# Attention values with the probabilities as the stationary operand and 65 columns of values moving, on eight cores

## The edit

The operands of the values matmul change places. For each of the 8 heads the 128x128 block of PT becomes the stationary operand and the 65 columns of values move, so a unit has 8 matmuls of 65 columns in place of 2 of 512. The accumulator is query-major (128 queries by 4 heads x 65 in each of two banks), opened by one matmul of a zero row over 260 columns. The step outT and its 8 transposes are gone; a vector step, `combine`, works for all 8 heads in one go on the copy in SBUF. The planner charges 0.245 us for the values of a unit (0.432 before), so the order of TensorE changes in the whole stage. Cut to its core:

```diff
@@ -1444,9 +1444,10 @@
     vv2 = sb("vv2", [128, 256], F32, st)
     m8 = sb("m8", [128, 24], F32, st)
     rsc = sb("rsc", [128, 16], F32, st)
-    rsb = sb("rsb", [128, 16], F32, st)
-    osb = [[sb("osb%d_%d" % (w, g), [65, 512], F32, st) for g in range(2)] for w in range(2)]
-    otmp = sb("otmp", [128, 4, 64], F32, st)
+    rsb = sb("rsb", [128, 24], F32, st)
+    osb = [sb("osb%d" % w, [128, 8, 65], F32, st) for w in range(2)]
+    otmp = sb("otmp", [128, 8, 64], F32, st)
+    zrow = sb("zrow", [1, 260], BF16, st)
     Vflat = m.Vsel[:].rearrange("p a g d -> p (a g d)")
     cols, modcol, ones = m.cols, m.modcol, m.ones
     wld, acc, gab = sb("wld", [128, 512], F32, st), sb("acc", [128, 512], F32, st), sb("gab", [128, 512], F32, st)
...
@@ -1523,6 +1524,7 @@
     MOD0 = 3
 
     UA, UB, UC, AHEAD, LATE, FAR = 0, 0.86, 0.6, 0.3, 0.15, 1.5
+    VALUES = 0.245
 
     def plan():
 
...
@@ -1608,26 +1608,29 @@
                     choice = "V"
                 elif behind and p_ready <= pe and pe + c <= slack:
                     choice = "P"
-                elif v_ready <= pe and pe + 0.432 <= latest:
+                elif v_ready <= pe and pe + VALUES <= latest:
                     choice = "V"
                 elif p_ready <= pe and pe + c <= latest and not ahead:
                     choice = "P"
-                elif v_ready <= p_ready and max(pe, v_ready) + 0.432 <= latest:
+                elif v_ready <= p_ready and max(pe, v_ready) + VALUES <= latest:
                     choice = "V"
                 elif max(pe, p_ready) + c <= latest and not ahead:
                     choice = "P"
-                elif max(pe, v_ready) + 0.432 <= latest:
+                elif max(pe, v_ready) + VALUES <= latest:
                     choice = "V"
                 else:
                     break
                 if choice == "V":
-                    pe = max(pe, v_ready) + 0.432
+                    pe = max(pe, v_ready) + VALUES
                     slot[m].append(("values", nv))
                     if vu in (len(SEL[vk]) - 1, NU[vk] - 1):
                         w = 1 if vu == NU[vk] - 1 else 0
-                        dve = max(dve, pe + 0.25) + 1.5
+                        dve = max(dve, pe + 0.25) + 0.9
                         osb_end[vk, w] = dve
                         vec.append(("out", vk, w))
+                        dve += 2.2
+                        rel["comb", vk, w] = dve
+                        vec.append(("comb", vk, w))
                     nv += 1
                     if nv == NUN:
                         break
@@ -1651,13 +1654,13 @@
         for n in range(nv, NUN):
             slot[NUN - 1].append(("values", n))
             if TILE[n] == (NOWN - 1, len(SEL[-1]) - 1):
-                vec.append(("out", NOWN - 1, 0))
+                vec += [("out", NOWN - 1, 0), ("comb", NOWN - 1, 0)]
         if nv < NUN:
-            vec.append(("out", NOWN - 1, 1))
+            vec += [("out", NOWN - 1, 1), ("comb", NOWN - 1, 1)]
         return slot, before, vec
 
-    LAST = [("outT", NOWN - 1, 0), ("outT", NOWN - 1, 1), ("mixT", NOWN - 1, 0)]
-    USES = {"chunk": (0, 1), "outT": (0, 1), "mixT": (0,)}
+    LAST = [("mixT", NOWN - 1, 0)]
+    USES = {"chunk": (0, 1), "mixT": (0,)}
 
     def uses(s):
         return USES.get(s[0]) or (s[2] % 2,)
...
@@ -1703,7 +1706,7 @@
     def sp_gates(e, k):
         i, p = ORDER[k], k % 2
         if k >= 2:
-            e.wait_ge(f_rel, FI["outT", k - 2, 1] + 1)
+            e.wait_ge(v_at, 2 * (k - 1))
         e.dma_start(out=gates[p][:], in_=m.g_scr[i, :, :]).then_inc(d_lb[p], 16)
 
     def sp_store(e, k):
@@ -1781,11 +1784,15 @@
                 e.wait_ge(v_osb, 2 * (2 * k + w) - 1 + g)
             if w == 0:
                 o = (s_ * 2 + g) * 66
-                lv = Vflat[:, o:o + 128]
+                rv = Vflat[:, o:o + 65]
             else:
-                o = idx * 132 + g * 66
-                lv = vwb[p][:].rearrange("p a d -> p (a d)")[:, o:o + 128]
-            mm = e.matmul(OB[g], lhsT=lv, rhs=PT[n % NPT][:, g * 512:(g + 1) * 512], start=(idx == 0), stop=(idx == nb - 1))
+                rv = vwb[p][:, idx, g * 66:g * 66 + 65]
+            if idx == 0:
+                e.matmul(OB[g][:, 0:260], lhsT=zrow[:, 0:128], rhs=zrow[:, :], start=True, stop=False)
+            for r in range(4):
+                h = 4 * g + r
+                mm = e.matmul(OB[g][:, r * 65:(r + 1) * 65], lhsT=PT[n % NPT][:, h * 128:(h + 1) * 128], rhs=rv,
+                              start=False, stop=(idx == nb - 1 and r == 3))
         mm.then_inc(p_o, 1)
 
     def pe_chunk(e, k, n, g):
@@ -1818,16 +1825,9 @@
         ka = mask_blocks(k, n)[j]
         return e.matmul(bank(n)[:, (ka % 4) * 128:(ka % 4 + 1) * 128], lhsT=mb[:, ka, :], rhs=identb[:], start=True, stop=True)
 
-    def pe_outT(e, k, n, j):
-        if j == 0:
-            e.wait_ge(v_osb, 2 * (2 * k + n + 1))
-        g, r = j // 4, j % 4
-        return e.transpose(out=bank(g)[:, r * 65:(r + 1) * 65], in_=osb[n][g][0:65, r * 128:(r + 1) * 128], identity=ident[0:65, 0:65])
-
     def pe_mixT(e, k, j):
         if j == 0:
-            e.wait_ge(f_rel, FI["outT", k, 1] + 1)
-            e.wait_ge(v_at, 4 * (k + 1))
+            e.wait_ge(v_at, 2 * (k + 1))
         return e.transpose(out=bank(0)[:, j * 128:(j + 1) * 128],
                            in_=attn[k % 2][:, 2 * j:2 * j + 2, :].rearrange("p h d -> p (h d)"), identity=ident[:])
 
...
@@ -1889,12 +1888,13 @@
                     pe_piece(e, *s[1:])
         e.wait_ge(a_e, NUN)
         e.wait_ge(g_wo, 16)
-        for i, s in enumerate(LAST):
-            pe_step(e, s)
-            if i < 2:
-                e.wait_ge(m.ff_tile[i], tile_landed(i))
-                for hf in range(2):
-                    project(e, m, i, hf)
+        for i in range(2):
+            e.wait_ge(m.ff_tile[i], tile_landed(i))
+            for hf in range(2):
+                project(e, m, i, hf)
+            if i == 0:
+                for s in LAST:
+                    pe_step(e, s)
 
 
     def act_chunk(e, step):
@@ -1954,6 +1954,7 @@
             e.tensor_tensor(out=m.Woutb[:, k, hf * 512:(hf + 1) * 512], in0=wld[:], in1=gab[:], op=ALU.mult).then_inc(g_wo, 1)
 
     def pool(e):
+        e.memset(zrow[:], 0.0).then_inc(g_z, 1)
         for g in range(2):
             zero_mq(e, g).then_inc(g_z, 1)
         for g in range(2):
@@ -1996,9 +1997,26 @@
             last = U0[k] + (len(SEL[k]) if w == 0 else NU[k])
             e.wait_ge(p_o, last)
             if k >= 1:
-                e.wait_ge(p_f, FI["outT", k - 1, w] + 1)
+                e.wait_ge(v_at, 2 * (k - 1) + w + 1)
             for g in range(2):
-                e.tensor_copy(out=osb[w][g][0:65, :], in_=OB[g][0:65, :]).then_inc(v_osb, 1)
+                e.tensor_copy(out=osb[w][:, 4 * g:4 * g + 4, :].rearrange("p r d -> p (r d)"), in_=OB[g][:, 0:260]).then_inc(v_osb, 1)
+
+        def combine(k, w):
+
+            p, ov = k % 2, osb[w]
+            gv = gates[p][:, :].rearrange("p (h b) -> p h b", b=3)[:, :, 1 + w]
+            e.wait_ge(v_osb, 2 * (2 * k + w + 1))
+            own(e.tensor_scalar(out=rsb[:, 0:8], in0=ov[:, :, 64], scalar1=1e-30, scalar2=None, op0=ALU.max))
+            after_own()
+            own(e.reciprocal(out=rsb[:, 8:16], in_=rsb[:, 0:8]))
+            after_own()
+            own(e.tensor_tensor(out=rsb[:, 16:24], in0=rsb[:, 8:16], in1=gv, op=ALU.mult))
+            after_own()
+            if 2 * k + w > 0:
+                e.wait_ge(v_at, 2 * k + w)
+            own(e.tensor_tensor(out=otmp[:], in0=ov[:, :, 0:64], in1=rsb[:, 16:24].unsqueeze(2).broadcast_to([128, 8, 64]), op=ALU.mult))
+            after_own()
+            e.tensor_tensor(out=attn[p][:], in0=attn[p][:], in1=otmp[:], op=ALU.add).then_inc(v_at, 1)
 
         def step(s):
             what, k, n = s
@@ -2065,31 +2083,6 @@
                         dst = MQ[p][g][a:a + 32, ka:ka + cnt, :].rearrange("p c (r q) -> p c r q", r=4)
                         ins = e.tensor_copy(out=dst, in_=src.unsqueeze(2).broadcast_to([32, cnt, 4, 128]))
                 ins.then_inc(f_rel, 1)
-            if what == "outT":
-                f = FI[s]
-                e.wait_ge(p_f, f + 1)
-                for g in range(2):
-                    ov = bank(g)[:, 0:260].rearrange("p (r d) -> p r d", d=65)
-                    gv = gates[p][:, 12 * g:12 * g + 12].rearrange("p (r b) -> p r b", b=3)[:, :, 1 + n]
-                    after_own()
-                    own(e.tensor_scalar(out=rsb[:, 0:4], in0=ov[:, :, 64], scalar1=1e-30, scalar2=None, op0=ALU.max))
-                    after_own()
-                    own(e.reciprocal(out=rsb[:, 4:8], in_=rsb[:, 0:4]))
-                    after_own()
-                    own(e.tensor_tensor(out=rsb[:, 8:12], in0=rsb[:, 4:8], in1=gv, op=ALU.mult))
-                    after_own()
-                    if 2 * k + n + g > 0:
-                        e.wait_ge(v_at, 2 * (2 * k + n) + g)
```

(29 more changed lines are left out.)

## The computation

```python
s_s = jnp.where(ok_s[:, :, None], s_s, NEG_INF)
p_s = jax.nn.softmax(s_s.reshape(B, N_KV, GQA_GROUP, Q_BLOCK, n_top * SEL_BLOCK), axis=-1)
p_s = p_s.reshape(s_s.shape)
o_s = jnp.einsum('bgrtnl,bgtnld->btgrd', p_s.astype(v_g.dtype), v_g)
...
s_w = jnp.where(ok_w, s_w, NEG_INF)
p_w = jax.nn.softmax(s_w, axis=-1)
o_w = jnp.einsum('bgrtk,bkgd->btgrd', p_w.astype(v_w.dtype), v_w)

return gblk[..., 0:1] * o_c + gblk[..., 1:2] * o_s + gblk[..., 2:3] * o_w
```

## Where the time went without the edit

| what | value |
|---|---|
| time, median of 3 runs | 2725.92 us (2725.05 to 2728.32) |
| span of the profiled execution, slowest core (core 2) | 2723.4 us |
| TensorE matmul busy | 2393.8 us, 88% |
| TensorE weight load busy | 1096.4 us, 40% |
| ScalarE busy | 1742.5 us, 64% |
| VectorE busy | 1196.5 us, 44% |
| attention stage, from the first to the last exponential | about 797 to 2178 us |
| mean granted TensorE clock of the cores | 0.941 to 0.946 |

### One profiled run, no edit

One profiled execution on the slowest core, in us unless ns is written; L12 is line 12 of the kernel. 1 busy time (PEld: TensorE's weight loads), 2 busy tenths in 40 slices (PEclk: granted clock), 3 DMA queues, 4 the chain that ended last, 5 costly groups with the idle time before them and its releaser, 6 DMA issues. The chain is left out here.

```text
span 2723.4 us, 46366 instructions; the slowest of 8 cores (2708.9 to 2723.4 us)
## 1 busy us (share of the span) xinstructions
PE 2393.8 (88%) x13416; PEld 1096.4 (40%) x13416; DVE 1196.5 (44%) x2651; ACT 1742.5 (64%) x2572; POOL 530.3 (19%) x441
## 2 busy tenths in 40 slices
PE   2588888887956899999999999999988779999999
PEld 1254444444422334344443444444333335444444
DVE  4444555554754413131331322333334446776676
ACT  0465666665435799999999999899888614111111
POOL 0112444342022000324232132130000011121110
PEclk8698888888978899999999999999999889999999
DMA  8999999993622101121201111110004053122203
GB/s 229 207 203 198 212 210 210 196 213 94 169 73 53 30 1 28 49 49 47 52 26 45 36 34 40 38 52 3 20 20 119 8 155 88 47 71 54 58 5 124
DMA packets 284421, 242.91 MB, mean 89 GB/s; under 512 B 208546, under 2 KB 241842, under 8 KB 283860
## 3 DMA queue, kind: packets, MB, share of 16 engines
q1 hardware_dynamic: 264660, 195.63, 30.0%
q0 software_dynamic: 19520, 44.31, 7.1%
HBM read 189.34 MB, written 25.45 MB: 79 GB/s over the span
## 5 line engine op out<-in xcount | busy, mean ns | idle before, releaser
L1915 ACT ACTIVATE PT<-bk 128x1024 bf16<-128x1024 f32 x1168 | 1138.7, 1024 | 157.9 <-PE bk L1769 97.7
L1769 PE MATMUL bk<-MQ,KTx 128*128 128x512 bf16 x2176 | 656.2, 382 | 24.8 <-DVE MQ L2066 15.6
L1788 PE MATMUL bk<-PT,Vreg 128*128 128x512 bf16 x2176 | 643.6, 379 | 11.0 <-DVE osb L2001 9.6
L588 PE MATMUL bk<-Wkv,xT 128*128 128x512 bf16 (+1 forms) x1024 | 239.4, 386 | 98.1 <-DMA xT<-xn 81.4
L1788 PEld LDWEIGHTS bk<-PT,Vreg 128*128 128x128 bf16 x2176 | 208.3, 97 | 283.1 <-issue 43.5
L2291 ACT ACTIVATE rst<-bk 128x512 f32<-128x512 f32 x128 | 76.5, 597 | 349.7 <-PE bk L2240 319.8
L1769 PEld LDWEIGHTS bk<-MQ,KTx 128*128 128x128 bf16 x2176 | 165.4, 98 | 254.4 <-issue 202.5
L2017 DVE TENSOR_SCALAR rsc<-bk 128x1 f32<-128x1 f32 x128 | 20.0, 156 | 498.7 <-PE bk L1811 487.6
L2255 PE MATMUL bk<-W2b,hid 128*128 128x512 bf16 x1024 | 222.3, 379 | 0.0
L698 ACT ACTIVATE xjunk<-Woutb 128x1024 bf16<-128x1024 f32 x128 | 135.5, 1059 | 104.6 <-DMA Woutb<-xr 90.2
L2369 DVE TENSOR_TENSOR KTx<-bk,KTx 128x512 f32<-128x512 f32 x256 | 175.8, 691 | 40.4 <-DVE KTx L2369 31.3
(11 more groups left out here) (242 smaller groups left out, 2860.7 us busy)
## 6 DMA issues: line engine op xcount, KB each, us to landing
Woutb<-xr SPq DMA_DIRECT2D x128, 512.0 KB, 5.4
wld<-w_ada POOLq DMA_DIRECT2D x64, 256.0 KB, 3.1
Vreg<-w_ff SPq DMA_DIRECT2D x32, 512.0 KB, 3.3
KTx<-xr SPq DMA_DIRECT2D x16, 512.0 KB, 5.6
out<-KTx SPq DMA_DIRECT2D x16, 512.0 KB, 2.7
KTx<-w_ada SPq DMA_DIRECT2D x2, 2048.0 KB, 22.0
xt_scr<-xT SPq DMA_DIRECT2D x16, 256.0 KB, 5.7
KTx<-w_in POOLq DMA_DIRECT2D x16, 256.0 KB, 6.8
```

Of the source, the lines that this page charges most:

```text
L588: e.matmul(o, lhsT=xT[q % 2][:, k, c0:c0 + 128], rhs=m.Wkv[:, k, 256:256 + n], start=(k == 0), stop=False)
L1769: mm = e.matmul(o, lhsT=lk, rhs=MQ[p][g][:, s_ // 16, :], start=True, stop=(mk is None))
L1788: mm = e.matmul(OB[g], lhsT=lv, rhs=PT[n % NPT][:, g * 512:(g + 1) * 512], start=(idx == 0), stop=(idx == nb - 1))
L1915: e.activation(out=PT[n % NPT][:], in_=SC[n % 2][:], func=AF.Exp).then_inc(a_e, 1)
```

## Timing with the edit

New time over old: 1.0169, so slower.

The changed kernel takes 2778.99 us (median of 5 runs), the kernel before 2725.62 us beside it: a ratio of 1.0169 (95% interval 1.014 to 1.0197), slower by about 1.7%. Some executions, of the kernel before too, are disturbed on one die and take up to 5% longer; the ratios leave them out.

What follows compares the result with a forecast made beforehand. ScalarE was taken to set the pace where the change acts; 17 us back in the middle, 33 us at the ends and about 4 us in the last branch sum to 54 us: 2672 us, 8 times in 10 between 2635 and 2712.

Steps and rivals of the forecast that it cites:

- the new matmuls are cheap on TensorE: Values on TensorE: eight matmuls spaced about 31 ns, 0.25 us a unit against about 0.43, freeing 210 us of TensorE.
- ScalarE gets back 17 us in the middle and 33 us at the ends: ScalarE's idle time: 17 of 45 us back in the long tiles, 33 of 126 us in the short tiles.
- the last branch needs no transposes, 4 us: End of the kernel: the last branch does without transposes, saving about 4 us by estimate.
- The way to the other side: TensorE's clock at half rate for part of the middle under thinner work, about 2760 us; slower was given 0.10.

## Review

### Why the prediction was wrong

**The main cause.** The forecast was 2672 us, and the kernel took 2778.99 us against 2725.62 us before. The change is slower because its planner, told that a unit's values take 0.245 us and not 0.432, puts them directly behind their own exponential and ahead of the next scores. 986 of 1168 units stand one unit behind their scores (60 before); from the end of an exponential over its values and the next scores to the next exponential but one it is 1.15 us, and the exponential between covers 0.93. ScalarE's waits for plain scores rose from 94 to 429, and the 850 units of the long tiles took 972.6 us in place of 922.6, which is the whole loss of the stage (1377.9 to 1427.7 us). With the values kept at least two units behind, and nothing else of the changed kernel altered, it took 2694.16 us, 1.6% less than the kernel before (2736.64 us beside it); with the old charge put back, 2694.81 us; and the old form in the new order took 2851.08 us, in one run.

**That the new matmuls are cheap on TensorE: right.** The forecast was 31 ns from one to the next, 0.25 us a unit, from a run of eight matmuls of 64 columns elsewhere in the kernel. In the changed kernel the scores behind a unit's values start 0.24 us after these (1507.38 to 1507.62), 30 ns each. The Trainium skill, page "TensorE: Matmul & The Clock Gate", section "Back-to-back issue gap", gives N/2.4 + 2.5 ns as the spacing of isolated matmuls of N columns at the full clock, by estimate 29.6 ns for 65 columns. The trace agrees with that figure. The same section says that it is too low at small N for a stream of weight loads and matmuls, and gives about 81 ns at 128 columns. Here the measurement decides: the stream had a new weight for each matmul, and in the kernel before five matmuls of 128 columns, each with a new weight too, took 0.28 us (1300.91 to 1301.19), 56 ns each.

**That ScalarE gets back 17 us in the middle and 33 us at the ends: wrong for this kernel, and this is the step that failed.** It counted the waits that a freer TensorE would shorten and none that a new order would add, though the diff shows that the number changed is also what the planner decides by. In the middle stretch, 1000 to 1900 us, ScalarE's busy time fell by 39 us (855.33 to 816.08); its waits for plain scores there grew from 20.0 to 69.4 us. At the ends nothing came back in this kernel either: 455.1 us against 455.3, where 33 us had been counted. For an order that doesn't wait, the middle term was about right and that of the ends too large: with values two units behind, ScalarE was busy for 870.84 us of the 900, 16 us more than before, and the 850 units of the long tiles took 902.7 us against 922.6, 20 us less, while the ends took 433.4 us, 22 us less. (The 20 us are more than the 16 because the exponentials also follow each other more closely, 0.96 us apart in a row where it was 0.98; idle time alone doesn't count that.) In all, the form in that order is worth 42 us (2736.64 to 2694.16), where the sum was 54. Why the ends gave less isn't shown.

**That the last branch needs no transposes, 4 us: about right by what the traces show.** From the start of the last exponential to the end of the program it took 546.2 us before and 540.3 us after, on the mean of the eight cores.

**The way to the other side: right that there was one, wrong in its cause.** The prediction named the clock, falling with the thinner work. It didn't: from 1000 to 1900 us it was granted at 1.00, the 2.4 GHz level, in the kernel before, in the changed one (TensorE busy for 742 us of 900) and with values two units behind (792 us). At the ends it hardly moved (0.88 to 0.86 up to 1000 us, 0.97 both times from 1900 us). The rival that came true, a wait put into the order by the planner, wasn't considered; a chance of 0.10 for slower was too small for a change that reorders a whole stage.

**That the form might cost by itself: not so.** Four times as many matmuls for the values and the opening matmuls of zeros are in the two kernels that take 2694 and 2695 us. Weights that can't be loaded before their exponential is done hardly count either: directly behind it, values started 0.16 us after its end in the changed kernel and 0.15 us after it in the old form, where the weights don't depend on it. What the form is worth is 1.5 to 1.6% of the time, in an order where the values don't wait.

### What to carry to other kernels

When an operation gets cheaper in a kernel whose order is planned by a cost model, predict from the new order, not from the old one with a smaller term: print the order, and count how many instructions now stand right behind what they wait for. On an in-order engine a consumer placed one step behind its producer holds all that stands behind it; here work that had slack was moved to where it had none, and the bottleneck engine paid for it. Keep a consumer behind work that must wait for the same event anyway (values of unit n behind the scores of unit n+2), and the wait costs nothing that these runs show (TensorE's waits of values for PT fell from 164.3 to 0.7 us).

### What the runs showed of the hardware

- A stream of matmuls with a new 128x128 bf16 stationary operand each and 65 moving columns ran at 30 ns from start to start, though one weight load's record lasts 97 ns (L1794, 8704 of them): the loads overlap each other's records and the matmuls.
- A hand-over between TensorE and ScalarE cost about 0.16 us each way (exponential's end to the values' start, the modelled end of the scores to the exponential's start).
- Two exponentials of 1.02 us each last 1.95 us in a row, so the second starts 0.93 us behind the first. In longer rows the distance is larger: 0.96 us where seven last 6.76 us (values two units behind). The chain from the start of an exponential over the next scores to the start of the next but one is 1.93 us by its parts, which fits these 1.91 us for two; that it is what holds them apart is argued, not tested.
- TensorE's clock stayed at 1.00 from 1000 to 1900 us, where its busy share fell from 96% to 82%, with pauses of about half a microsecond.
